# Hybrid decoder step: two-head attention turns, a four-quadrant triangular inverse, and the preparation of the last head pair moved to the projection

**Profiler page.** One profiled execution on the slowest core, in us unless ns is written; L12 is line 12 of the kernel. 1 busy time (PEld: TensorE's weight loads), 2 busy tenths in 40 slices (PEclk: granted clock), 3 DMA queues, 4 the chain that ended last, 5 costly groups with the idle time before them and its releaser, 6 DMA issues.

```text
span 875.3 us, 15637 instructions
## 1 busy us (share of the span) xinstructions
PE 776.1 (89%) x6843; PEld 477.1 (55%) x6843; DVE 364.1 (42%) x684; ACT 181.4 (21%) x396; POOL 70.2 (8%) x84
## 2 busy tenths in 40 slices
PE   6999999999998799987999953999999999999830
PEld 5777776666688789975644541444334433443210
DVE  1000377877555755536655557200000000000976
ACT  2321234435133222240300010011111111111200
POOL 0030000000000000004240001000000000103230
PEclk9999999999979999998999965999999999999975
DMA  5892111000070000000069512799889998999862
GB/s 196 281 382 75 58 49 49 24 1 1 23 209 3 3 16 4 4 3 1 17 200 420 222 37 72 301 425 352 332 342 428 428 403 346 426 404 398 327 240 106
DMA packets 36314, 166.52 MB, mean 190 GB/s; under 512 B 13572, under 2 KB 16132, under 8 KB 29844
## 3 DMA queue, kind: packets, MB, share of 16 engines
q1 hardware_dynamic: 26432, 130.33, 38.8%
q0 software_dynamic: 7280, 25.96, 8.1%
q10 hardware_dynamic: 2532, 9.21, 2.7%
HBM read 143.65 MB, written 21.87 MB: 189 GB/s over the span
## 4 chain that ended last, share of the span: by engine, by line
PE 76%; DVE 11%; DMA 6%; issue 3%; ACT 3%; POOL 1%; ACTq 0%; POOLq 0%; DVEq 0%
PE ps L1292 18%; PE ps L762 16%; PE ps L1315 9%; PE ps L1172 7%; PE ps L970 2%; PE ps L954 2%; DMA arena<-expert_rows,smalli 2%; PE ps L988 2%; PE ps L942 1%; PE ps L1278 1%; PE ps L809 1%; DVE arena L1801 1%; PE ps L917 1%; PE ps L781 1%; DMA expert_rows<-arena 1%
## 5 line engine op out<-in xcount | busy, mean ns | idle before, releaser
L1292 PE MATMUL ps<-arena 128*32 128x512 f32 (+2 forms) x800 | 183.3, 595 | 1.9 <-issue 1.0
L762 PE MATMUL ps<-arena 128*128 128x256 f32 (+1 forms) x640 | 164.2, 414 | 1.6 <-DVE arena L1701 1.6
L762 PEld LDWEIGHTS ps<-arena 128*128 128x128 f32 x640 | 121.0, 192 | 36.8 <-issue 1.9
L1292 PEld LDWEIGHTS ps<-arena 128*32 128x32 f32 (+2 forms) x800 | 68.0, 139 | 108.2 <-issue 106.9
L1315 PE MATMUL ps<-arena 128*32 128x512 f32 (+2 forms) x400 | 93.2, 601 | 6.6 <-ACT arena L1631 6.6
L2192 DVE TENSOR_TENSOR arena<-arena,ps 128x512 f32<-128x512 f32 x13 | 8.9, 688 | 159.7 <-PE ps L1292 159.7
L1315 PEld LDWEIGHTS ps<-arena 128*32 128x32 f32 (+2 forms) x400 | 33.5, 140 | 57.7 <-issue 50.8
L1172 PE MATMUL ps<-arena 128*128 128x512 f32 (+1 forms) x160 | 62.9, 594 | 0.0
L1172 PEld LDWEIGHTS ps<-arena 128*128 128x128 f32 (+1 forms) x160 | 26.0, 178 | 33.0 <-issue 32.4
L2198 DVE COPY arena<-ps 128x512 f32<-128x512 f32 x13 | 9.0, 691 | 65.3 <-PE ps L1315 65.3
L635 POOL DMA_INDIRECT arena<-x_rows,smalli x13 | 12.3, 947 | 290.0 <-PE ps L1278 206.9
(11 more groups left out here) (350 smaller groups left out, 1034.2 us busy)
## 6 DMA issues: line engine op xcount, KB each, us to landing
arena<-in_w_gate SPq DMA_DIRECT2D x16, 2048.0 KB, 10.2
arena<-in_w_up SPq DMA_DIRECT2D x16, 2048.0 KB, 13.4
arena<-in_w_down SPq DMA_DIRECT2D x16, 2048.0 KB, 17.1
arena<-in_win SPq DMA_DIRECT2D x20, 512.0 KB, 3.7
expert_rows<-arena POOLq DMA_DIRECT2D x15, 512.0 KB, 11.9
expert_rows<-arena ACTq DMA_DIRECT2D x10, 512.0 KB, 9.8
arena<-in_wo SPq DMA_DIRECT2D x1, 4096.0 KB
arena<-in_x_prompt ACTq DMA_DIRECT2D x4, 512.0 KB, 6.6
```

Of the source, the lines that this page charges most:

```text
L762: ins = mm(ps[:, bank_of[part, ct], 0:n], ring[:, ct % RING, k, :], xT[:, k, lo:lo + n], start=k == 0, stop=k == KT - 1)
L1292: ins = mm(ps[lo:hi, bank, :], xgT[b % 2][:, k, lo:hi], W[place(nm, x)][:, k, :], start=k == 0, stop=k == KT - 1)
```

**Timings so far.**

| what | before |
|---|---|
| median of 3 runs | 878.27 us |
| profiled execution, its time and its span | 877.14 us, 875.3 us |
| TensorE busy (PE) | 776.1 us, 89% |
| VectorE busy (DVE) | 364.1 us, 42% |
| ScalarE busy (ACT) | 181.4 us, 21% |
| 151 to 178 us, attention beside the projection: PE, DVE busy | 27.00, 21.89 us |
| 287 to 296 us, in wy(1): PE, DVE busy, granted clock | 5.96, 7.86 us, 1.00 |
| 318 to 346 us, wy(2): PE, DVE, ACT busy | 26.85, 15.90, 8.04 us |
| mean of one level mask on DVE (L1882), one addition (L1891), one copy of X turned on ACT (L1526), in wy(2) | 422, 425, 385 ns |
| reciprocal over 576 columns (L1801) | 3.76 us |

**Reference program.**

```python
# attention, banded blocks of 128
s = jnp.einsum("bnqhgd,bnkhd->bnhgqk", qb, kw) * ATT_SCALE
p = sink_softmax(s, mask, sinks)
o = jnp.einsum("bnhgqk,bnkhd->bnqhgd", p, vw)
...
# RWKV-7
kk = heads(k * wt["k_k"][l])
kk = kk / jnp.maximum(jnp.sqrt(jnp.sum(kk * kk, -1, keepdims=True)), 1e-12)
k = k * (1.0 + (a - 1.0) * wt["k_a"][l])
new_state, y = wkv7_scan(state, rh, wh, kh, vh, -kk, kk * ah)
...
# one step of wkv7_scan
sa = jnp.einsum("bhij,bhj->bhi", S, a_t)
S = S * w_t[:, :, None, :] + sa[..., None] * b_t[:, :, None, :] + v_t[..., None] * k_t[:, :, None, :]
y = jnp.einsum("bhij,bhj->bhi", S, r_t)
```

**Change tried.** Turns 0 to 7 of the attention take two query heads of both key/value heads instead of four of one. The vector a is no longer scaled by its norm before it is used: the inverse squared norm (1/max(norm2, 1e-24), written as min(1/norm2, 1e24)) is put into b, and the root on ScalarE is gone. The preparation of pair 3 begins beside tiles 18 and 19 and ends in wy(0). X is turned by whole-array transposes of 128 x 128, whose result has the chunks of odd s in the lower half of the rows; the level products are laid out so that they visit all four quadrants of the array, with results in two banks for each group. At the last level the identity is added to the masked W1, and the product is copied out by ScalarE instead of being added by VectorE.

```diff
@@ -378,6 +378,20 @@
...
+
+        def turned(a, q, s, h):
+
+            c = (s // 2) * P + h * 64
+            return a[par_rows(s % 2), c:c + 64]
+
+        def crossed(a, q, s, h):
+
+            c = h * (32 * slots(q)) + (s // 2) * 64
+            return a[par_rows(s % 2), c:c + 64]
+
+        def two_banks(q, g):
+
+            return ps[:, 4 + 2 * g:6 + 2 * g, 0:32 * slots(q)].rearrange("p b (s c) -> p b s c", c=64)
@@ -803,11 +817,12 @@
...
                     pe.wait_ge(sem("s_read"), n)
                 if n < 8:
-                    nb, kv = n // 2, n % 2
-                    r = slice(kv * 64, kv * 64 + 64)
-                    for g in range(4):
-                        ins = mm(ps[:, 3 + g // 2, (g % 2) * 256:(g % 2) * 256 + 256],
-                                 qT[r, g, nb * P:(nb + 1) * P], kT[r, nb * P:(nb + 2) * P], start=True, stop=True)
+                    nb, pair = n // 2, n % 2
+                    for g in range(2):
...
                 if n < 8:
-                    nb, kv = n // 2, n % 2
-                    r = slice(kv * 64, kv * 64 + 64)
-                    mm(ps[r, 5, :], Vt[:, nb, r], PT[:, 0, :], start=True, stop=False)
-                    ins = mm(ps[r, 5, :], Vt[:, nb + 1, r], PT[:, 1, :], start=False, stop=True)
+                    for kb in range(2):
+                        for kv in range(2):
+                            ins = mm(ps[par_rows(kv), 5, 0:256], Vt[:, n // 2 + kb, par_rows(kv)],
+                                     PT[:, kb, kv * 256:kv * 256 + 256], start=kb == 0, stop=kb == 1)
@@ -861,8 +876,6 @@
...
                 pe.wait_ge(sem(("hsum_in_a", "hsum_in_b")[n % 2]), n // 2 + 1)
-                if n < 6:
-                    pe.wait_ge(sem("mixed"), 2 * (6 + n // 2 * 3 + n % 2))
                 s = SQ[:, n % 2, :]
@@ -885,6 +898,7 @@
                         p_turn(k - 2)
                     for n in head_sums_after(ct):
                         head_sum(n)
+            head_sum(6)
@@ -930,8 +944,7 @@
...
 
-                if q == 1:
-                    head_sum(6)
+                if q == 0:
                     head_sum(7)
@@ -949,15 +962,12 @@
...
                 def turn_x(l, g, bank):
                     pe.wait_ge(sem("x_ready"), 10 * q + 2 * l + g + 1)
-                    for s, h in quads():
-                        r, c = par_rows(h), slice(s * 64, (s + 1) * 64)
-                        ins = mm(ps[r, bank, c], X[g][r, c], ident[r, r], start=True, stop=True)
+                    for c in range(0, 64 * S, P):
+                        ins = pe.transpose(ps[:, bank, c:c + P], X[g][:, c:c + P], ident)
                     ins.then_inc(sem("xt2_ps"), 1)
 
-                if q == 1:
-                    pe.wait_ge(sem("bonus_read"), 4)
                 for g in range(2):
-                    turn_x(0, g, 6 + g)
+                    turn_x(0, g, 1 + 2 * g)
...
                     gram(K4, g, "kg_ps")
...
                         if l > 1:
                             pe.wait_ge(sem("x_ready"), 10 * q + 2 * (l - 1) + g + 1)
+                        if q == 0 and l == 1 and g == 1:
+                            pe.wait_ge(sem("bonus_read"), 4)
                         for s, h in quads():
-                            r, c = par_rows(h), slice(s * 64, (s + 1) * 64)
-                            ins = mm(ps[r, 4 + g, c], BG[g][r, s * P + 64:(s + 1) * P], X[g][r, c], start=True, stop=True)
+                            ins = mm(ps[par_rows(s % 2), 4 + 2 * g + h, (s // 2) * 64:(s // 2) * 64 + 64],
+                                     BG[g][par_rows(h), s * P + 64:(s + 1) * P], X[g][par_rows(h), s * 64:(s + 1) * 64],
+                                     start=True, stop=True)
                         ins.then_inc(sem("w1_ps"), 1)
                         if l > 1:
-                            turn_x(l - 1, g, 2 + g)
+                            turn_x(l - 1, g, 2 * g)
                     if l == 1:
+                        pe.wait_ge(sem("kg_ev"), 2 * q + 2)
                         for g in range(2):
-                            pe.wait_ge(sem("kg_ev"), 2 * q + 2)
+                            pe.wait_ge(sem("xt2_ev"), 10 * q + g + 1)
                             for s, h in quads():
                                 r = par_rows(h)
-                                ins = mm(ps[r, g, s * 64:(s + 1) * 64], KG[g][r, s * P + 64:(s + 1) * P],
+                                ins = mm(ps[r, 1 + 2 * g, s * 64:(s + 1) * 64], KG[g][r, s * P + 64:(s + 1) * P],
                                          toks(TOK[3], q, g, s, h), start=True, stop=True)
                             ins.then_inc(sem("akv_ps"), 1)
                     for g in range(2):
                         pe.wait_ge(sem("w1_ev"), 10 * q + 2 * (l - 1) + g + 1)
                         pe.wait_ge(sem("xt2_ev"), 10 * q + 2 * (l - 1) + g + 1)
                         for s, h in quads():
-                            r, c = par_rows(h), slice(s * 64, (s + 1) * 64)
-                            if l < L:
-                                ins = mm(ps[r, 6 + g, c], XT[g][r, c], W1[g][r, c], start=True, stop=True)
-                            else:
-                                ins = mm(ps[r, 6 + g, c], W1[g][r, c], XT[g][r, c], start=True, stop=True)
+                            xt, w1 = turned(XT[g], q, s, h), crossed(W1[g], q, s, h)
+                            ins = mm(ps[par_rows(h), 4 + 2 * g + s % 2, (s // 2) * 64:(s // 2) * 64 + 64],
+                                     *((xt, w1) if l < L else (w1, xt)), start=True, stop=True)
                         ins.then_inc(sem("xl_ps"), 1)
@@ -1440,9 +1452,9 @@
...
                 if n < 8:
-                    nb, kv = n // 2, n % 2
-                    r = slice(kv * 64, kv * 64 + 64)
-                    ins = A(mixA[r, :, nb * P:(nb + 1) * P], ps[r, 5, :].rearrange("p (g t) -> p g t", g=4), ACT.Copy)
+                    nb, pair = n // 2, n % 2
+                    ins = A(mixA[:, 2 * pair:2 * pair + 2, nb * P:(nb + 1) * P],
+                            ps[:, 5, 0:256].rearrange("p (g t) -> p g t", g=2), ACT.Copy)
@@ -1454,11 +1466,6 @@
...
-
-            def prep_norm(j):
-                act.wait_ge(sem("hsum_ps"), 2 * j + 1)
-                A(SQ[:, 0, 0:NP_], ps[:, 7, :], ACT.Sqrt)
-                T.up(A(SQ[:, 0, NP_:NT], ps[:, hsum_bank(2 * j), 0:NS], ACT.Sqrt), "norm_read")
@@ -1491,10 +1498,9 @@
...
-                    if k >= 3 and k % 3 == 0:
-                        prep_norm(k // 3 - 1)
+                    if k in (2, 5, 8, 10):
+                        prep_square(k // 3)
                     if k % 3 == 2:
-                        prep_square(k // 3)
                         prep_exps(k // 3)
@@ -1526,14 +1530,18 @@
...
                 for g in range(2):
-                    xt_copy(0, g, 6 + g)
+                    xt_copy(0, g, 1 + 2 * g)
...
                 for l in range(1, L):
                     for g in range(2):
-                        xt_copy(l, g, 2 + g)
+                        xt_copy(l, g, 2 * g)
+                for g in range(2):
+                    act.wait_ge(sem("xl_ps"), 10 * q + 2 * (L - 1) + g + 1)
+                    T.up(A(XT[g][:, 0:W].rearrange("p (s b c) -> p b s c", b=2, c=64), two_banks(q, g), ACT.Copy),
+                         "t_ready")
...
                 if n < 8:
-                    nb, kv = n // 2, n % 2
...
                     T.link(TT(Sn, ps[:, 3:5, :].rearrange("p a (g w) -> p (a g) w", g=2), m, ALU.add), "s_read")
-                    sink = par[:, SINK + 4 * kv:SINK + 4 * kv + 4]
+                    sink = par[:, SINK:SINK + 8].rearrange("p (k g) -> p k g", k=2)[:, :, 2 * pair:2 * pair + 2]
                 else:
@@ -1796,12 +1804,13 @@
...
                 s = SQ[:, 0, :]
                 if 0 in parts:
-                    dve.wait_ge(sem("norm_read"), j + 1)
-                    T.link(TSc(s, s, 1e-12, None, ALU.max), "dve_step")
-                    T.link(dve.reciprocal(s, s), "dve_step")
+                    T.up(TT(B4[:, j, :], B4[:, j, :], A4[:, j, :], ALU.mult), "dve_step")
+                    dve.wait_ge(sem("hsum_ps"), 2 * j + 1)
+                    dve.reciprocal(s[:, 0:NP_], ps[:, 7, :])
+                    T.link(dve.reciprocal(s[:, NP_:NT], ps[:, hsum_bank(2 * j), 0:NS]), "norm_read")
                 if 1 in parts:
-                    T.link(TT(A4[:, j, :], A4[:, j, :], s, ALU.mult), "dve_step")
-                    T.link(TT(B4[:, j, :], B4[:, j, :], A4[:, j, :], ALU.mult), "dve_step")
+                    dve.wait_ge(sem("dve_step"), T.n["dve_step"])
+                    T.link(STT(B4[:, j, :], s, 1e24, B4[:, j, :], ALU.min, ALU.mult), "dve_step")
@@ -1835,13 +1844,17 @@
...
                     if k < 9:
                         row_max(k)
-                    if k % 3 == 2:
+                    if k in (2, 5, 8):
                         prep_a(k // 3)
                     if k >= 3 and k % 3 == 0:
-                        prep_b(k // 3 - 1, range(2))
```

(51 more changed lines are left out.)

**Predicted.** TensorE was taken to set the time in both changed stages, taking turns with VectorE in the chunk stage. Attention 15 us plus chunk stage 22 us gave about 37 us saved: 841 us, between 829 and 856.

**Effect.** New time over old: 0.968, so faster.

The changed kernel takes 849.24 us, the median of four runs (848.29 to 850.5), against 876.95 us for the kernel before beside it (875.3 to 880.53, four runs): a ratio of 0.968, 95% interval 0.9644 to 0.9716. It is 3.2% faster, 27.7 us by the medians; I had forecast 841 us, a gain of 37 us.

The account below looks back on a forecast made before the run.

Parts of the forecast that it names:

- forecast terms of the chunk stage: Chunk stage: pairs 2 and 3 give 9 us, pair 1 15.5, the sample 1, pair 0 loses 3; sum 22 us.
- The attention turn: Attention beside the projection tiles: two kv heads side by side save about 1.9 us in each of eight turns, 15 us.
- the dropped root and wait: Projection tiles: dropping the root and the wait for the tile's mix saves a few us more, within the 15 us counted.
- The last pair's preparation: Chunk stage: its removal takes 11 us out of pair 1; pair 0, taking part of it, loses 3 us net.
- The levels: Chunk stage: a level falls from 3.11 us to 2.1 to 2.2 us, giving 4.5 us a pair and 1 us for the sample.
- The way to end slower: Chunk stage: more waits halve the clock, costing 32 us against attention's 15 us back, about 896 us; slower had chance 0.03.

**Why the prediction was right, and which term of it was off.**

The forecast was 841 us, within 829 to 856, faster with a chance of 0.95; the kernel took 849.24 us, a ratio of 0.968 (0.9644 to 0.9716). It held, with a gain of 27.7 us where 37 us were forecast. In part that is luck: the new levels were put at 19 us and gave 7.6 to 9.5, the move of the last pair's preparation was put at 3.5 us net and gave 8.9, and these two errors partly cancel. (The forecast terms of the chunk stage add up to 22.5 us and not 22, those of the slower outcome to 895 us and not 896.)

**What made the kernel faster.** TensorE set the time before and after, and the change takes 28.5 us out of its busy time (776.1 to 747.6 us) while the span falls by 28.4 us. The largest part is the attention turn: its value product fell from 1.86 to 1.01 us and its scores from 1.92 to 1.06 us, in eight turns. With the old turn put back alone the kernel took 863.55 us. With the last pair's preparation put back into wy(1), the chunk stage of pair 1, it took 858.12 us, with the old levels 856.86 us. By the ratios to the kernel before on each one's chip (0.9826, 0.9773 and 0.9759, against 0.968) the three parts are worth 1.46, 0.93 and 0.79% of some 877 us: 12.8, 8.2 and 6.9 us, which add up to the 28 us measured, though each of them is known only to about 3 to 4 us. In single traces, up to the first product of wy(4), they come to 16.2, 8.9 and 9.5 us, together 34.6 us, where the whole change had won 31.1 us by then.

**The attention turn, forecast 15 us of the 37 with the dropped root and wait.** Right. Setting two matmuls on different halves of the rows, or of the columns, halved both blocks, also for 128 x 256 products, of which the rows before had no example. The tiles up to the end of the projection got 16.9 us shorter, 13.7 us of that by the lengths of eight turns; what is left, some 3 us, was not isolated. VectorE, 23.93 us busy in 151 to 178 us, did not take it back.

**The last pair's preparation, put too low.** I counted 11 us out of wy(1) and 7.5 us into wy(0) (a gain of 4.5 us there turned into a loss of 3). The price in wy(0) was too high: put back alone, the preparation adds 13.1 us to wy(1) and takes 3.7 us from wy(0) and its entry. That its steps on VectorE fell partly into time in which that engine waited anyway is likely, but was not isolated. Net 8.9 us by the medians, where my terms give 3.5.

**The levels: the step that failed.** A level of the inverse is, for each of two groups of chunks, a first product and a turn of X, and then a second product and an addition. I took it from 3.11 us to 2.1 or 2.2, and with it 4.5 us from each of four pairs and 1 us from the sample, 19 us. A level takes 2.53 us, pair 2 gained 2.5 us (27.9 to 25.3), and the old levels put back cost only 7.6 us by the medians. The trace of that run has 9.5 us up to wy(4), of which the stretch behind gave 1.8 us back at a granted clock of 1.00 (0.92 in the changed kernel). Pair 3 kept only 0.7 us of its 2.5, as 1.9 us went into its last products and waits. The mistake was to price a block of eight products at 0.24 us, from long runs of products of the same shape (0.7 us for 32 recorded matmuls), and a turn by the length of its transposes. In the level the two alternate, 64 x 64 tiles and the whole array, and each starts 0.37 to 0.40 us after the one before. That alternating is the reason was shown by turning X in 64 x 64 tiles as well: the blocks then start 0.23 us apart. That run also put products with the identity in place of transposes; but in the kernel before, where only products stand, the same 32 matmuls of the projection took 8.07 us behind 64-row tiles and 7.87 us behind whole-array ones, and two equal value products took 1.00 us (behind whole-array matmuls) and 0.86 us (behind one of their own shape). The price could have been read there. The Trainium skill, TensorEngine Tiling (Array Packing), under Key Properties, says that changing the tiling mode, and not just the tile, drains TensorE; the traces show a cost that fits this, 0.14 to 0.17 us for each change in a level.

**Why that fix bought nothing.** With all turns in 64 x 64 tiles the kernel took 849.63 us. A level then takes 2.29 us at best, bounded by the chain product, turn, ScalarE copy, second product, addition. TensorE also waits for nothing that the profile shows: 5.2 us between 230 and 400 us, against 2.3 us, with single waits of 1.1 us. The instruction queue moved 0.43 MB in 26 packets between 230 and 345 us, where it had moved 0.38 MB in 23 in the changed kernel: the turns are more instructions now. The number of instructions alone does not explain the waits: the kernel before runs more of them (15637 against 15460) and has 0.8 us of such waits in the same 170 us, and the one with the old levels (15688) has 1.3 us. The Trainium skill, Runtime: NRT & Kernel Launch, under Instruction fetch mechanics, says that an engine's instructions are refilled in blocks of 16 KiB through a DMA queue of its own; the packets have that size (0.43 MB in 26). But no run here ties a wait to one, and the cause of these waits is open.

**What was given back later.** From the first product of wy(4) to the output projection the changed kernel takes 59.0 us where it took 57.8. The preparation no longer takes a square root, so the last table that ScalarE had loaded was that of the exponential, and the group norm now loads that of the root, 1.28 us, in the chain of waits. With the load moved into idle time of ScalarE in wy(1), the end of that stretch got 1.4 us shorter; moved to wy(4), between copies that TensorE waits for, it cost 1.3 us there and the stretch stayed at 58.8 us. The Trainium skill, ScalarE: Activation LUTs, under What ACT_TABLE_LOAD costs, gives 1283 ns for the load and a drain of 1380 ns with it; the trace agrees on the load, and shows no drain: the copy ahead of it ends at 398.50 us, the root starts at 399.82 us. From the output projection to the end the changed kernel took 442.2 us, the kernel before 440.6. That is no loss that the record shows: nothing was changed there, and the traces of the six other kernels have 438.7 to 443.2 us for it. In the two first named, the first expert block took 16.9 us of products and 15.9 us, at a mean granted clock of 0.78 (510 to 532 us) and 0.83 (540 to 562 us before).

**The way to end slower** was a clock at half speed in the chunk stage, 896 us. The granted clock was 1.00 in pairs 1 and 2, with TensorE busy 23.20 of 26.4 us and 23.04 of 25.4 us.

**What to carry to other kernels.**

Price a short block of matmuls in the company in which it will run: the length per matmul from a long run of one shape leaves out what it costs to change the tile shape, here some 0.15 us for a block of 0.24 us. Look for that price in the rows at hand: the first matmul behind a change of shape against the next one like it. When a block gets shorter, write down the next ring of waits at once (here copy, product and addition, 2.3 us a level), for that is what the gain ends at. When a change drops a function from ScalarE, look at which table it leaves for the next user, and load that one in idle time. Before a change of clock between two traces is put down to an edit, look at the same stretch in the traces of all the other kernels.

**What the runs showed of the hardware.**

- Two matmuls with 128 rows of contraction and 64 columns each, on different column halves, run side by side: 1.01 us for four of 256 columns, against 1.86 us for two of 512 in one half. Two with 64 rows each and all 128 columns, here writing different banks, also do: 1.06 against 1.92 us.
- Blocks of eight 64 x 64 products that alternate with two whole-array transposes start 0.37 to 0.40 us apart, and 0.23 us apart when the turns are 64 x 64 products too: 0.14 to 0.17 us for each change. Products alone show a like cost: 8.07 us behind 64-row tiles, 7.87 us behind whole-array ones.
- A load of ScalarE's table takes 1.28 us. In the chain of waits it cost 1.4 us, in idle time nothing that shows.
- The granted clock of one stretch differs between executions of nearly the same code. In the 59 us between the first product of wy(4) and the output projection TensorE was granted 0.59 in 366 to 370 us, being busy all of those 4 us; the kernel before shows the same dip (0.57 in 397 to 401 us), and so do the runs with X turned in 64 x 64 tiles (0.57) and with the load in wy(4) (0.61). With the load in wy(1) there was none behind the first 4 us of the stretch, and with the old levels none at all, although the load stood where it does in the changed kernel. Between the changed kernel and the one with the load in wy(1) that is 1.9 us of the stretch, more than the load itself. What sets it was not found.
